# The sample tokens' high and low halves as one standing operand of 128 columns in four projections

## The diff under test

In the sample tile of the four projections the high half (64 columns) and the low half (64 columns) stand side by side as one operand of 128 columns (`first_pair` for U and V, `own_pair` for O1 and O2). `stacked` moves the weights' low half and then their high half past it: two passes for three, and a product of low with low comes with them. Rows 0 to 63 of the bank then hold the sums of the high half and rows 64 to 127 those of the low half, and VectorE adds the two: in U and V by `fold` (a copy to SBUF and an add into the bank, ahead of the gelu), in O1 and O2 by a second add to the residual. For U and V ScalarE and VectorE write the sample tile's halves twice, once into the pair and once where later stages read them; in O1 and O2 they are written into the pair alone. `own_pair` takes the place of two small tables in SBUF, of which the bias for the router is loaded into a buffer of its own. Left out of the diff below are the loads of these tables and the counts that wait for them.

```diff
...
         regW, regWr = region("regW", 7680)
         cst = sb("cst", C_END)
         pv = sb("pv", V_END)
-        rv = sb("rv", R_END)
-        wpool = sb("wpool", 2 * P)
+        pair, pair_r = region("pair", KD * P)
+        rv, wpool = pair[:, 0:R_BIAS], pair[:, R_BIAS:R_BIAS + 2 * P]
+        bias = sb("bias", LG)
         wst = sb("wst", AH * P)
         wrt = sb("wrt", KD * LG)
         stat = sb("stat", 8 * 40)
...
         A_hi, Y_f, Y_lo = v3(regAr, 0, KD, N), v3(regY, 0, KD, N), v3(regYr, 0, KD, N)
         B_f, B_lo = v3(regB, 0, KD, N), v3(regBr, 0, KD, N)
+        first_pair, own_pair = v3(regSr, 5 * D, KD, P), v3(pair_r, 0, KD, P)
         YT = B_f
         LP, LS = POOLB + SEQ, POOLB + DS
...
             return ps[:, :].rearrange("p (b h l) -> p h b l", b=4, h=XH)[:, :, :, 0:DS]
-        def sample_of(tokens, q):
-
-            c = SEQ + 4 * DS * (q // 2)
+        def sample_of(tokens, q, c0):
+
+            c = c0 + 4 * DS * (q // 2)
             return tokens[:, q % 2:KD:2, c:c + 4 * DS].rearrange("p h (b i) -> p h b i", b=4)
         YT3 = [v3(regW, 4096 + D * k, KD, P) for k in range(3)]
...
                     ins.then_inc(signal, 1)
+            def stacked(out, stays, moves, first, last, signal=None):
+
+                nc.tensor.matmul(out, stays, moves[1], start=first, stop=False)
+                ins = nc.tensor.matmul(out, stays, moves[0], start=False, stop=last)
+                if signal is not None:
+                    ins.then_inc(signal, 1)
+
             def roots(q):
                 pe.wait_ge(s_cst, 16)
...
                     for k in range(KD):
                         if k in (0, 4):
                             pe.wait_ge(x_lo[1], 1 if (t, k) == (0, 0) else t + 2)
-                        product(ps[0:r, 0:DA], (A_hi[:, k, cols_of(t)], Y_lo[:, k, cols_of(t)]),
-                                chunk_ready((name, k)), k == 0, k == KD - 1, full[b] if k == KD - 1 else None)
+                        if t < NPT:
+                            product(ps[:, 0:DA], (A_hi[:, k, cols_of(t)], Y_lo[:, k, cols_of(t)]),
+                                    chunk_ready((name, k)), k == 0, k == KD - 1, full[b] if k == KD - 1 else None)
+                        else:
+                            stacked(ps[:, 0:DA], first_pair[:, k, :], chunk_ready((name, k)),
+                                    k == 0, k == KD - 1, full[b] if k == KD - 1 else None)
                     if name == "V" and 2 <= t < 5:
                         roots(t - 2)
...
                             hi = O_own[k]
                         tokens = A_hi[:, k, cols_of(t)] if t > 0 else A0_hi[:, k, :]
                         for h in range(2):
-                            product(ps[h][0:r, :], (tokens, B_lo[:, k, cols_of(t)]),
-                                    (hi[:, 512 * h:512 * h + 512], lo[:, 512 * h:512 * h + 512]),
-                                    k == 0, k == KD - 1, full[2 * (t % 2) + h] if k == KD - 1 else None)
+                            moves = hi[:, 512 * h:512 * h + 512], lo[:, 512 * h:512 * h + 512]
+                            signal = full[2 * (t % 2) + h] if k == KD - 1 else None
+                            if t < NPT:
+                                product(ps[h][:, :], (tokens, B_lo[:, k, cols_of(t)]), moves, k == 0, k == KD - 1, signal)
+                            else:
+                                stacked(ps[h][:, :], own_pair[:, k, :], moves, k == 0, k == KD - 1, signal)
                 if 0 < t < NT:
                     tx_norm(t - 1)
                 if t in (3, 5):
...
             def out_half(t, h, midway=None):
-                r = rows_of(t)
                 pe.wait_ge(x_lo[3], 16 if t < NPT else 20)
                 b = 4 + t % 2 if h == 0 else 1 + 2 * (t % 2)
                 ps = take(("O2", t, h), b)
                 for k in range(KD):
-                    product(ps[0:r, :], (A_hi[:, k, cols_of(t)], B_lo[:, k, cols_of(t)]),
-                            chunk_ready(("XB" if h else "XA", k)), k == 0, k == KD - 1,
-                            full[b] if k == KD - 1 else None)
+                    moves = chunk_ready(("XB" if h else "XA", k))
+                    signal = full[b] if k == KD - 1 else None
+                    if t < NPT:
+                        product(ps[:, :], (A_hi[:, k, cols_of(t)], B_lo[:, k, cols_of(t)]), moves,
+                                k == 0, k == KD - 1, signal)
+                    else:
+                        stacked(ps[:, :], own_pair[:, k, :], moves, k == 0, k == KD - 1, signal)
                     if k == KD // 2 and midway is not None:
                         midway()
...
             def tokens_hi(stage, t, src):
-                nc.scalar.activation(A_hi[:, :, cols_of(t)], src[:, :, cols_of(t)], ACT.Copy).then_inc(x_hi[stage], 1)
+                if t == NPT and stage < 2:
+                    pair_hi = (own_pair, first_pair)[stage][:, :, 0:TS]
+                    ins = nc.scalar.activation(pair_hi, src[:, :, cols_of(t)], ACT.Copy)
+                if t < NPT or stage > 0:
+                    ins = nc.scalar.activation(A_hi[:, :, cols_of(t)], src[:, :, cols_of(t)], ACT.Copy)
+                ins.then_inc(x_hi[stage], 1)
             def gelu(name, dst, t):
                 r = rows_of(t)
...
             columns_hi(0)
             for t in range(NT):
+                if t == NPT:
+                    act.wait_ge(s_bn, NT)
                 gelu("V", V, t)
                 emptied(act, ("U", t))
                 u = U[0:rows_of(t), t, :]
                 nc.scalar.activation(u, u, ACT.Gelu_apprx_tanh).then_inc(s_ug, 1)
-            act.wait_ge(s_bn, NT + 1)
+            act.wait_ge(s_bn, NT + 2)
             nc.scalar.activation(bst[:, 27:36], bst[:, 18:27], ACT.Sqrt).then_inc(s_lrt, 1)
             def z_copies(j):
...
                 hi_of(act, ("XA", k))
             for q in range(4):
                 ps, _ = filled(act, ("TO", q))
-                nc.scalar.activation(sample_of(A_hi, q), heads_of(ps), ACT.Copy).then_inc(s_oh, 1)
+                nc.scalar.activation(sample_of(own_pair, q, 0), heads_of(ps), ACT.Copy).then_inc(s_oh, 1)
             act.wait_ge(s_wv_wxb, 32)
             for k in range(KD):
                 hi_of(act, ("XB", k))
...
             def tokens_lo(stage, t, src, dst):
                 dve.wait_ge(x_hi[stage], t + (2 if stage == 1 else 1))
-                tt(dst[:, :, cols_of(t)], src[:, :, cols_of(t)], A_hi[:, :, cols_of(t)].bitcast(F32),
-                   ALU.subtract).then_inc(x_lo[stage], 1)
+                if t == NPT and stage < 2:
+                    pair = (own_pair, first_pair)[stage]
+                    ins = tt(pair[:, :, TS:2 * TS], src[:, :, cols_of(t)], pair[:, :, 0:TS].bitcast(F32), ALU.subtract)
+                if t < NPT or stage > 0:
+                    ins = tt(dst[:, :, cols_of(t)], src[:, :, cols_of(t)], A_hi[:, :, cols_of(t)].bitcast(F32),
+                             ALU.subtract)
+                ins.then_inc(x_lo[stage], 1)
+
+            def fold(ps, signal):
+
+                link(nc.vector.tensor_copy(junk1[0:TS, 0:DA], ps[TS:P, 0:DA]))
+                tt(ps[0:TS, 0:DA], ps[0:TS, 0:DA], junk1[0:TS, 0:DA], ALU.add).then_inc(signal, 1)
             def root_1(t):
                 r = rows_of(t)
                 g = rstd(1, t)
-                nc.vector.sem_inc(s_xs, 1)
+                if t == NPT:
+                    ps, sg = filled(dve, ("U", t))
+                    fold(ps, s_xs)
+                else:
+                    nc.vector.sem_inc(s_xs, 1)
                 ts_(diag[0:r, t, 0:r], ident[0:r, 0:r], g, None, ALU.mult).then_inc(s_dg, 1)
             for h in range(2):
...
             for q in range(3):
                 emptied(dve, ("N1", q))
-            dve.wait_ge(s_rv, 48)
+            dve.wait_ge(s_rv, 64)
             dve.wait_ge(s_zero, 2)
             for t in range(NT):
                 r = rows_of(t)
+                if t == NPT:
+                    ps, sg = filled(dve, ("V", t))
+                    fold(ps, s_bn)
                 emptied(dve, ("V", t))
                 if t > 0:
-                    dve.wait_ge(s_bn, t)
+                    dve.wait_ge(s_bn, t + t // NPT)
                 link(nc.vector.bn_stats(bst[0:r, 36:42], V[0:r, t, :]))
                 nc.vector.bn_aggr(bst[0:r, 42 + 2 * t:44 + 2 * t], bst[0:r, 36:42]).then_inc(s_bn, 1)
-            dve.wait_ge(s_bn, NT)
+            dve.wait_ge(s_bn, NT + 1)
             mv = bst[:, 42:60].rearrange("p (t c) -> p t c", c=2)
             ts_(bst[:, 18:27], mv[:, :, 1], EPS, None, ALU.add).then_inc(s_bn, 1)
-            dve.wait_ge(s_bn, NT + 1)
+            dve.wait_ge(s_bn, NT + 2)
             ps, sg = filled(dve, ("WS",))
             tt(v3(wst, 0, AH, P), ps[:, :].rearrange("p (h i) -> p h i", h=AH),
...
                     dve.wait_ge(s_xr[t // 3], 48)
                 ps, sg = filled(dve, (name, t, h))
                 x = X[0:r, t, 512 * h:512 * h + 512]
```

(14 more changed lines are left out.)

## The computation

```python
def trunk_layer(x, ...):
    p = rmsnorm(x, g_mix) @ w_in
    a_u = gelu(p[..., OFF_AU:OFF_AV])                                 # U
    a_v = layernorm(gelu(p[..., OFF_AV:OFF_BB]), ln_a_g, ln_a_b)      # V
    y_a = chunk_gate(a_u, a_v, w_s, b_s)
    ...
    x = x + concatenate([y_a, y_b, y_c]) @ w_out                      # O1
    x = x + cross_attn(rmsnorm(x, g_x), mem_k, mem_v, w_xq, w_xo)     # o @ w_xo: O2
    x = x + hier_moe(rmsnorm(x, g_ffn), ...)
    return x, new_conv, new_pool, a_v
```

## The kernel as it stood

| | |
|---|---|
| time, median of 3 runs | 1084.09 us (1083.44 to 1084.73) |
| span of the profiled execution | 1080.0 us |
| PE busy | 1028.7 us, 95%, 5381 matmuls |
| PEld busy | 859.0 us, 80% |
| DVE busy | 652.2 us, 60% |
| ACT busy | 537.2 us, 50% |
| POOL busy | 182.6 us, 17% |

### One profiled run, no edit

The page is one execution under the profiler, slowest core; times in us unless marked ns, Lnnn a source line. Parts: engine busy times, 40 slices in busy tenths (PEclk is TensorE's granted clock), DMA queues, the critical chain, the costliest instruction groups (busy, mean ns, idle before and its releaser), DMA issues. The chain is left out here.

```text
span 1080.0 us, 14388 instructions
## 1 busy us (share of the span) xinstructions
PE 1028.7 (95%) x5381; PEld 859.0 (80%) x5381; DVE 652.2 (60%) x1209; ACT 537.2 (50%) x917; POOL 182.6 (17%) x135
## 2 busy tenths in 40 slices
PE   8999999999999999999999999959999999999966
PEld 6998998898886789998657888747888888888722
DVE  4526755356554730004653146779999999999537
ACT  6634433315222522124453022259999999999522
POOL 0003221000000102100003000012222576322100
PEclk9999999999999999999999999959999999999988
DMA  9702111244001761106462011369999999999185
GB/s 318 205 1 72 44 40 39 98 152 155 1 1 32 236 200 40 59 1 255 174 234 79 1 39 59 130 235 420 420 418 419 396 406 409 401 393 380 38 332 189
DMA packets 55037, 203.06 MB, mean 188 GB/s; under 512 B 10551, under 2 KB 19248, under 8 KB 41400
## 3 DMA queue, kind: packets, MB, share of 16 engines
q1 hardware_dynamic: 44183, 181.61, 44.5%
q0 software_dynamic: 10784, 20.52, 5.2%
HBM read 189.52 MB, written 28.36 MB: 202 GB/s over the span
## 5 line engine op out<-in xcount | busy, mean ns | idle before, releaser
L512 PE MATMUL bank<-regA_r,regW_r 128*128 128x352 f32 (+1 forms) x456 | 149.0, 327 | 0.0
L511 PE MATMUL bank<-regA_r,regW_r 128*128 128x352 f32 (+1 forms) x456 | 148.8, 326 | 0.0
L1499 ACT ACTIVATE regY_r<-expert_w 128x1024 fp32r<-128x1024 f32 x105 | 109.5, 1064 | 4.8 <-DMA expert_w<-in_we 3.1
L349 POOL TENSOR_TENSOR regW_r<-regW,regW_r 128x1024 fp32r<-128x1024 f32 x19 | 47.2, 2487 | 348.1 <-ACT regW_r L336 348.1
L510 PE MATMUL bank<-expert_w_r,regS_r 128*128 128x512 f32 x256 | 103.7, 405 | 1.4 <-DVE regS_r L2262 1.4
L1499 ACT ACTIVATE regW_r<-expert_w 128x1024 fp32r<-128x1024 f32 x87 | 90.9, 1063 | 5.3 <-PE bank L512 2.9
L2244 DVE TENSOR_TENSOR expert_w_r<-expert_w,regY_r 128x1024 fp32r<-128x1024 f32 x74 | 88.9, 1216 | 0.0
L510 PE MATMUL bank<-regY_r,regW_r 128*128 128x352 f32 (+1 forms) x264 | 87.4, 331 | 0.5 <-ACT regB L1180 0.5
L511 PEld LDWEIGHTS bank<-regA_r,regW_r 128*128 128x128 f32 x456 | 85.9, 188 | 0.4
L512 PEld LDWEIGHTS bank<-regA_r,regW_r 128*128 128x128 f32 x456 | 85.6, 188 | 0.0
L2434 POOL DMA_INDIRECT regW<-normed_tokens,idx x32 | 44.8, 1400 | 207.2 <-DVE idx L2173 119.6
(11 more groups left out here) (364 smaller groups left out, 2447.5 us busy)
## 6 DMA issues: line engine op xcount, KB each, us to landing
expert_w<-in_we SPq DMA_DIRECT2D x96, 1024.0 KB, 8.7
regY<-in_cache_mem_v SPq DMA_DIRECT2D x6, 1024.0 KB, 7.4
regW<-in_wbc SPq DMA_DIRECT2D x11, 512.0 KB, 3.5
regS<-in_x_prompt SPq DMA_DIRECT2D x8, 512.0 KB, 6.5
regX<-in_x_prompt SPq DMA_DIRECT2D x8, 512.0 KB, 5.9
regW<-in_wq SPq DMA_DIRECT2D x8, 512.0 KB, 3.4
regA<-in_kct SPq DMA_DIRECT2D x4, 1024.0 KB, 7.9
normed_tokens<-regS SPq DMA_DIRECT2D x8, 512.0 KB, 2.6
```

The lines of the kernel that those rows point to most:

```text
L349: eng.tensor_tensor(lo, raw, hi.bitcast(F32), ALU.subtract).then_inc(w_lo[name], 1)
L511: nc.tensor.matmul(out, stays[1], moves[0], start=False, stop=False)
L512: ins = nc.tensor.matmul(out, stays[0], moves[0], start=False, stop=last)
L1499: nc.scalar.activation(part_hi[u % HI], part_raw[n % RAW], ACT.Copy).then_inc(m_wh, 1)
```

## Forecast, written ahead of the run

TensorE was taken to bound the four projections; of 10.1 us removed, 6.9 (U, O1, first half of O2) + 0.2 (V) - 0.7 (O2's end) = 6.4 us were to remain, giving 1077.9 us, range 1075.5 to 1081.5.

## Measured

Run time stayed within half a per cent, down by 0.45%.

| | before | changed |
|---|---|---|
| time, median of 20 runs each | 1083.4 us | 1078.84 us |
| ratio, with 95% interval | | 0.9955 (0.9946 to 0.9964) |
| span of the profiled execution | 1080.0 us | 1077.6 us |
| PE busy, matmuls | 1028.7 us, 5381 | 1018.5 us, 5333 |

What follows compares the result with a forecast made beforehand.

Steps and rivals of the forecast that it cites:

- whole passes are gone: Four projections: 8 passes fewer in U, 8 in V, 16 each in O1 and O2, 10.1 us of TensorE.
- joining the halves on VectorE: Fold's copy and add ahead of V's gelu cost about 1.2 us; second add at O2's end 0.67 us.
- O1 hands over to ready work: Behind O1: the next work's operands are ready, so O1's 3.7 us count in full.
- counter-case: Waits behind V, O1 and in routing lower TensorE's clock, 7.2 us; keys delayed 1.4 us; 1086.3 us in all.
- U and V: U's 1.4 us count in full; V's 1.4 us shrink to 0.2 because the fold delays the gelu.
- The first half of O2: O2's first half is followed by its second half, so its 1.85 us count in full.
- The second half of O2: At O2's end VectorE is busy with routing: 1.85 us of passes gain nothing, second add costs 0.67 us.

## Afterwards

### Why the prediction came out right, and where its sum was off

The prediction was 6.2 us faster than the time before (its terms add up to 6.4 us); measured are 4.6 us by the medians, and 0.36 to 0.54% by the ratio. The direction, the range and the main mechanism were right; two terms were not, and the clock was left out of the sum. That the time itself came within 0.9 us of the forecast is in part luck: the kernel before measured 0.7 us less than the 1084.09 us that the forecast started from.

- **The main cause of the gain: whole passes are gone.** The prediction held that halving the standing columns doesn't shorten a pass, so that 48 passes and 10.1 us of TensorE go. TensorE has 48 matmuls and 10.2 us of busy time less (5381 to 5333, 1028.7 to 1018.5 us), and the passes of 384 columns start 0.17 us apart in V's sample tile with 128 standing columns as with 64. With the two-pass tiles alone, and VectorE's joining of the halves left out (which leaves the sample tokens without the share of their low halves), the kernel took 1074.84 us, 0.78% less than before.
- **The main cause of the shortfall: joining the halves on VectorE.** The changed kernel took 1078.76 us beside the 1074.84 of the kernel without the joining, a difference of 3.9 us by the medians and of 0.37%, 4.0 us, by the ratios. By the traces 1.1 us of it lie behind V, 1.6 ahead of the memory's keys and 0.9 at O2's end. The prediction counted 1.9 us (1.2 behind V, 0.7 at O2's end).
- **The step that failed: O1 hands over to ready work.** The prediction counted O1's 3.7 us in full. What follows O1, the product for the memory's keys, needs the two PSUM banks that O1's sample tile has just filled, and the residual adds empty them: before, two adds took 1.30 us together and ended just with the transposes; now four take 2.84 us and end 1.6 us behind them, and TensorE waits 1.71 us. From the first of `w_in`'s last three tiles to the keys' first pass the time fell by 1.92 us (143.57 to 141.65) and not by 3.7; with O1 back to three passes it was 143.50. Beginning the keys with two other banks removed the wait but not the loss: 1.27 us of waiting came back at a later chunk of the keys' weights (chunk 4), whose low half VectorE makes behind those adds. Without the second add the same stretch fell by 3.48 us. The prediction had these delayed keys in its counter-case, at 1.4 us, but not in its sum.
- **U and V: right.** 1.4 us for U and 0.2 for V were forecast, and U and V together gained 1.6 us (71.89 to 70.26). The wait of the transposes behind V grew from 0.23 to 1.42 us, as the copy and the add (0.56 us each) stand ahead of the gelu; with V back to three passes U and V took 0.28 us more.
- **The first half of O2: right.** 1.85 us were forecast, 1.84 measured (73.44 to 71.60).
- **The second half of O2: right in kind, a little small.** The passes there were to gain nothing and the second add to cost 0.67 us. The stretch grew by 0.88 us (70.80 to 71.68); with three passes and one add it was 70.83, and with two passes and one add 70.74, so TensorE's passes there are indeed free.
- **The clock: the counter-case came true in one place of its three.** The counter-case was that longer waits behind V, behind O1 and in the routing let TensorE's clock fall, at 2.4 us each; the sum held nothing of it. Behind V the granted clock fell to half, 1.2 GHz, in four of the five traces with a wait of 1.41 or 1.42 us, and it cost 1.5 us in three of them and 2.5 us in the fourth; in three traces with a wait of 0.23 to 0.29 us it stayed at 2.4 GHz. Behind O1, with the wait of 1.71 us, it stayed at 2.4 GHz in all four traces that have this wait, and in the routing it is at half in the trace of the kernel before as well. What the clock takes of the median stays open. Of the changed kernel's 20 timed executions nine had a mean granted clock of 0.974 or 0.975 and took 1080.0 us on average, six had 0.978 and took 1076.6, and of the 32 executions of the kernel before that ran beside the experiments none was below 0.977. But these 3.4 us are more than the fall behind V cost in any trace, and two of the four traces with the fall have a mean of 0.977 themselves.

By the traces the four stretches with the projections sum to 1.63 + 1.92 + 1.84 - 0.88 = 4.5 us, before what the clock takes. The kernel's start, up to U's third tile and with a later wait in U, is not in this sum: it took 19.96 us in the one trace of the kernel before and 20.2 to 21.2 us in the seven traces with the change, so whether the change costs something there is open. The difference of a single pair of profiled executions (2.4 us) would have misled: their start and one late landing of weights alone differ by 2.3 us.

### What to carry to other kernels

Where TensorE never waits, a removed pass is worth its distance to the next pass, but only up to the next hand-over: look for who empties the PSUM bank that the following work takes, and put the time of that work, doubled where the change doubles it, beside the time that TensorE has in between; look also at what the same engine does next for TensorE, since the delay can come back there. An add of 64 rows cost VectorE here as much as one of 128 (0.67 to 0.69 us), so joining two halves of a tile costs a whole operation each time; keep it where VectorE has slack (U, the first half of O2) and out of tails where VectorE sets the end (the second half of O2) or where a few TensorE passes are all that is gained (V).

### What the runs showed of the hardware

- Behind V the same kernel, with waits of TensorE of 1.42 and 1.31 us and 0.41 us of transposes between them, kept its full clock (1.00 from 90 to 94 us) in one execution and ran at half of it (0.50 from 91.43 to 96.30 us) in another. The Trainium skill (TensorE: Matmul & The Clock Gate, Part 1) says that the default state is throttled and that activity releases the throttle; the trace agrees as far as the fall comes with these two waits, but the waits did not bring it every time.
- An add of 64 x 512 from PSUM took 0.67 to 0.69 us, one of 128 x 512 0.69 us: the number of rows made no difference. The Trainium skill (VectorE: DVE Perf Modes, the section on the TRN2 errata) gives an fp32 add a time from its columns alone, 0.69 us for 512 by its formula, and the trace agrees.
